# A two-block layer on one core: the memory's products ahead of the first output gate, other order of softmaxes and norms, first tile in halves, one lift ahead of the turned scan output

### What does this kernel compute?

```python
h = modulate(rms_norm(x, g_mix), sh_m, sc_m)
qa, ka, va, qm, km, vm, og, ig, fg = split(h @ w_in)
attn = dilated_attention(rms_norm(qa) * scale, rms_norm(ka), va)    # softmax over 256 keys
qm, km = silu(causal_short_conv([qm, km]))
log_i, log_f = ig + b_i, log_sigmoid(fg + b_f)
# memory (mLSTM), all 256 tokens at once in the kernel; b = cumsum(log_f), m = running maximum
d = exp(b[t] - b[s] + log_i[s] - m[t])            # for s <= t
s_qk = (qm @ km.T) * d
hm = (s_qk @ vm) / max(abs(sum_s(s_qk)), exp(-m))
hm = sigmoid(og) * rms_norm(hm)
x = x + gt_m * (concat(attn, hm) @ w_out)
x = x + gt_f * ((silu(h2 @ w_gate) * (h2 @ w_up)) @ w_down)         # h2 = modulate(rms_norm(x))
```

### What was edited?

The first tile is loaded as two transfers of 1 MB, and the products of token block 0 with it run over the first four chunks for pieces 0 and 2 before they wait for the second transfer. ScalarE waits for the small constants after its first square and not ahead of it. In the first block the third lift of the attention output stands ahead of the transposes of the scan output. In the second mixer the two output gate products stand later, the memory's products wait for two heads at a time and stand ahead of the second gate, and the order of the softmaxes, sums, divisions, rsqrts, tanhs and table loads on VectorE and ScalarE differs.

```diff
--- before.py
+++ after.py
@@ -155,8 +155,8 @@
     for n in range(1, LEVELS):
         i, h = (n - 1) // 2, (n - 1) % 2
         p += [(f"in_g{i}", h)] + level(n)
-    p += [("in_g3", 1), ("g_O", 0), ("g_O", 1), ("up_att", 0), ("up_att", 1), ("g_OT", 0), ("g_OT", 1)]
-    p += [("up_att", 2), ("up_att", 3), ("up_hg", 0), ("up_hg", 1), ("up_hg", 2), ("up_hg", 3)]
+    p += [("in_g3", 1), ("g_O", 0), ("g_O", 1), ("up_att", 0), ("up_att", 1), ("up_att", 2), ("g_OT", 0), ("g_OT", 1)]
+    p += [("up_att", 3), ("up_hg", 0), ("up_hg", 1), ("up_hg", 2), ("up_hg", 3)]
     p += [("out0", 0), ("out1", 0)]
     p += half("n2T", 0) + [("out0", 1), ("peer_q0", 0, 0), ("keys", 0, 0, 0), ("peer_q0", 0, 1), ("keys", 0, 0, 1), ("out1", 1)]
     p += [("peer_q1", 0), ("peer_q2", 0), ("keys", 0, 1), ("keys", 0, 2)] + half("n2T", 1)
@@ -168,10 +168,9 @@
     p += half("n3T", 1) + [("ple0", 1), ("ple1", 1), ("in2_q", 0), ("in2_k", 0)] + half("n4T", 1)
     p += [("in2_v", 0), ("in2_q", 1), ("in2_k", 1), ("in2_v", 1)] + cols("in2_qm") + cols("in2_km")
     p += [("d_qT", b) for b in range(NB)] + [("d_kT", b) for b in range(NB)] + [("if_parts",), ("in2_vm", 0), ("in2_if",)]
-    p += [("d_S", 0, i, g) for i in range(2) for g in range(2)] + [("in2_vm", 1), ("in2_og", 0)]
-    p += [("d_S", 1, i, g) for i in range(2) for g in range(2)]
-    p += [("m_cols",), ("m_M", 0), ("m_M", 1)] + [("m_S", h) for h in range(GH)] + [("in2_og", 1)]
-    p += [("m_num", b, i) for b in range(NB) for i in range(2)]
+    p += [("d_S", 0, i, g) for i in range(2) for g in range(2)] + [("in2_vm", 1), ("m_cols",), ("m_M", 0), ("m_M", 1)]
+    p += [("d_S", 1, i, g) for i in range(2) for g in range(2)] + [("m_S", h) for h in range(GH)] + [("in2_og", 0)]
+    p += [("m_num", b, i) for b in range(NB) for i in range(2)] + [("in2_og", 1)]
     p += [("d_PT", 0, 0, q) for q in range(2)] + [("d_PT", 1, sb, q) for sb in range(NB) for q in range(2)]
     p += [("d_Y", 0), ("d_Y", 1), ("catT", 0)]
     p += [("out2_0", 0), ("catT", 1), ("out2_1", 0), ("out2_0", 1)] + half("n5T", 0)
@@ -356,7 +355,7 @@
         c_landed, home_landed, if_landed, gates_out = (
             sem(n) for n in ("c_landed", "home_landed", "if_landed", "gates_out"))
         x_landed = [sem(f"x_landed{b}") for b in range(NB)]
-        zeros_made = sem("zeros_made")
+        zeros_made, first_half = sem("zeros_made"), sem("first_half")
         ident_landed, const_landed, lane_landed = sem("ident_landed"), sem("const_landed"), sem("lane_landed")
         keys_landed = sem("keys_landed")
         rows_landed, mask_landed, pT_landed = sem("rows_landed"), sem("mask_landed"), sem("pT_landed")
@@ -441,11 +440,16 @@
                     wait_product(sp, "g_A", 0, 1)
                     sp.dma_start(subkeys, a["subkeys"]).then_inc(keys_landed, 16)
                 slot = n % W_SLOTS * TILE
+                if n == 0:
+                    t = wring[:, 0:TILE].rearrange("p (c n) -> p c n", c=k)
+                    rows_ = a[src][0:D, :].rearrange("(c p) n -> p c n", p=P)[:, :, c0:c0 + w]
+                    sp.dma_start(t[:, 0:4], rows_[:, 0:4]).then_inc(first_half, 16)
+                    sp.dma_start(t[:, 4:8], rows_[:, 4:8]).then_inc(tile_landed[0], 16)
+                    sp.dma_start(x[:, 1, :], a["x"][P:S, :]).then_inc(x_landed[1], 16)
+                    continue
                 sp.dma_start(wring[:, slot:slot + k * w].rearrange("p (c n) -> p c n", c=k),
                              a[src][r0:r0 + k * P, :].rearrange("(c p) n -> p c n", p=P)[:, :, c0:c0 + w])\
                   .then_inc(tile_landed[n % W_SLOTS], 16)
-                if n == 0:
-                    sp.dma_start(x[:, 1, :], a["x"][P:S, :]).then_inc(x_landed[1], 16)
                 if n == 1:
                     sp.dma_start(gains[:, :], a["gains"]).then_inc(rows_landed, 16)
                     sp.dma_start(const[:, 0:C_IDENT], a["const"][:, 0:C_IDENT]).then_inc(const_landed, 16)
@@ -599,7 +603,17 @@
                         begin(name, h)
                         last.then_inc(product_done, 1)
 
-            by_block("in_hf", 0, hT)
+            first_tile = wring[:, 0:TILE].rearrange("p (c n) -> p c n", c=KD)
+            pe.wait_ge(first_half, 16)
+            for pieces, halves in (((0, 2), (0, 1)), ((1,), (0, 1)), ((3,), (0, 1))):
+                for c0 in halves:
+                    if c0:
+                        tile("in_hf", KD, 512)
+                    for n in pieces:
+                        o = ps[:, BANK[("in_hf", n // 2)], n % 2 * S:n % 2 * S + P]
+                        for c in range(4 * c0, 4 * c0 + 4):
+                            nc.tensor.matmul(o, first_tile[:, c, n * P:(n + 1) * P], hT[:, c, 0:P], start=(c == 0),
+                                             stop=(c == KD - 1), skip_group_check=True)
             pe.wait_ge(h_ready, 2)
             turn("n1T", h_t, [1])
             wait_turned("n1T", [1])
@@ -669,13 +683,13 @@
                 wait_moved(pe, "a_Y", b)
             lifted("up_att", 0)
             lifted("up_att", 1)
+            lifted("up_att", 2)
             for b in range(NB):
                 pe.wait_ge(g_out, b + 1)
                 o = begin("g_OT", b)
                 for c in range(4):
                     last = nc.tensor.transpose(o[:, c * P:(c + 1) * P], o_t[:, b, c * P:(c + 1) * P], ident)
                 last.then_inc(product_done, 1)
-            lifted("up_att", 2)
             lifted("up_att", 3)
             for b in range(NB):
                 wait_moved(pe, "g_OT", b)
@@ -906,9 +920,6 @@
 
             scored(0)
             by_rows("in2_vm", hT2, blocks=[1])
-            by_rows("in2_og", hT2, blocks=[0])
-            scored(1)
-
             pe.wait_ge(m_rows, 1)
             o = begin("m_cols")
             for n, row in enumerate((5, 7)):
@@ -923,15 +934,15 @@
                                             const[0:GH, C_SEL + (2 * i + g) * P:C_SEL + (2 * i + g + 1) * P],
                                             gl[0:GH, 6, :], start=True, stop=True)
                 last.then_inc(product_done, 1)
+            scored(1)
             pe.wait_ge(qkm_ready, 1)
             for h in range(GH):
                 o = begin("m_S", h)
                 nc.tensor.matmul(o[:, 0:S], qkm[:, 4 + h, 0:P], qkm[:, h, :], start=True, stop=True)
                 nc.tensor.matmul(o[:, S:S + P], qkm[:, 4 + h, P:S], qkm[:, h, P:S], start=True, stop=True)\
                   .then_inc(product_done, 1)
-            by_rows("in2_og", hT2, blocks=[1])
-
-            pe.wait_ge(m_A, GH)
+            by_rows("in2_og", hT2, blocks=[0])
+
             pe.wait_ge(m_ones, NB)
             for b in range(NB):
                 wait_moved(pe, "in2_vm", b)
@@ -939,12 +950,15 @@
                 def pair(s_b, h):
                     return DT0[:, h, b * P:(b + 1) * P] if s_b == 0 else DT1[:, h, :]
                 for i in range(2):
+                    pe.wait_ge(m_A, 2 * i + 2)
                     o = begin("m_num", b, i)
                     for h in (2 * i, 2 * i + 1):
                         for s_b in range(b + 1):
                             last = nc.tensor.matmul(o[:, h % 2 * (P + 1):(h % 2 + 1) * (P + 1)], pair(s_b, h),
                                                     vm[:, s_b, h, :], start=(s_b == 0), stop=(s_b == b))
                     last.then_inc(product_done, 1)
+
+            by_rows("in2_og", hT2, blocks=[1])
 
             def probs_turned(b):
                 pe.wait_ge(d_normed, b + 1)
@@ -1067,6 +1081,8 @@
 
                 n = norm_stat(k, b)
                 link(nc.scalar.activation(h_t[:, b, :], x[:, b, :], ACT.Square, accum_out=stat(ms, n)))
+                if (k, b) == (0, 0):
+                    act.wait_ge(lane_landed, 16)
                 link(nc.scalar.activation(stat(lnms, n), stat(ms, n), ACT.Ln, bias=eps, scale=1.0 / D))
                 nc.scalar.activation(stat(rstd, n), stat(lnms, n), ACT.Exp, scale=-0.5).then_inc(rstd_ready, 1)
 
@@ -1082,7 +1098,6 @@
                              src=ps[:, o, :].rearrange("p (c t) -> p c t", c=4))
 
             log_and_exp()
-            act.wait_ge(lane_landed, 16)
             for b in range(NB):
                 act.wait_ge(x_landed[b], 16)
                 rms(0, b)
@@ -1309,8 +1324,6 @@
                   .then_inc(emptied("in2_og", b), 1)
 
             probs(0)
-            og_tanh(0)
-            probs(1)
             move(mcols, "m_cols", n=16)
             wait_moved(act, "m_cols")
             link(nc.scalar.activation(emt, mcols[:, 8:16], ACT.Exp, scale=-1.0))
@@ -1319,17 +1332,21 @@
                 nc.scalar.activation(DT0[:, h, :], DT0[:, h, :], ACT.Exp, bias=mcols[:, h:h + 1])
                 nc.scalar.activation(DT1[:, h, :], DT1[:, h, :], ACT.Exp, bias=mcols[:, GH + h:GH + h + 1])\
                   .then_inc(m_Dexp, 1)
+            probs(1)
+            og_tanh(0)
+            log_and_exp()
+            rsqrt(M_STAT)
+            rsqrt(M_STAT + 1)
+            exp_and_tanh()
```

(16 more changed lines are left out.)

### Where does the old version spend its time?

How to read it: one execution, slowest core, us unless ns; L and a number is a source line. 1 busy time by engine, 2 the same in 40 slices (tenths; PEclk the granted TensorE clock), 3 DMA queues, 4 the chain that set the end, 5 groups by cost and what they waited for, 6 DMA issues and landing times.

```text
span 1344.4 us, 12494 instructions
## 1 busy us (share of the span) xinstructions
PE 1220.1 (91%) x4454; PEld 735.7 (55%) x4454; DVE 789.9 (59%) x1878; ACT 229.8 (17%) x592; POOL 319.9 (24%) x276
## 2 busy tenths in 40 slices
PE   8999999978988989678889896888999999999998
PEld 7767987654544544233333342333457559888743
DVE  3766874569675877777786775656357752220101
ACT  2133210121111111112211112112201421000000
POOL 0100000124544444354545444452000000000000
PEclk9999999989989999888899999999999999999999
DMA  8441656399999999999999999999656634575540
GB/s 308 149 165 63 250 203 227 143 396 399 395 420 421 422 414 420 417 421 403 419 422 420 422 395 421 421 421 389 243 204 242 206 115 147 190 238 146 188 156 31
DMA packets 92732, 399.16 MB, mean 297 GB/s; under 512 B 6464, under 2 KB 9920, under 8 KB 59776
## 3 DMA queue, kind: packets, MB, share of 16 engines
q0 software_dynamic: 37440, 270.30, 48.9%
q1 hardware_dynamic: 55232, 128.08, 27.1%
HBM read 397.30 MB, written 1.06 MB: 296 GB/s over the span
## 4 chain that ended last, share of the span: by engine, by line
PE 57%; DMA 23%; DVE 14%; ACT 2%; issue 2%; POOL 1%; SPq 0%; DVEq 0%; ACTq 0%
DMA big<-in_peer_uv,idx_t 20%; PE ps L526 16%; PE ps L771 11%; PE ps L514 10%; DVE big L1824 6%; PE ps L1030 6%; PE ps L596 3%; PE ps L992 2%; PE ps L664 2%; DMA wring<-in_w_in 1%; PE ps L715 1%; DMA wring<-in_peer_wq 1%; PE ps L693 1%; PE ps L574 1%; POOL big L1397 1%
## 5 line engine op out<-in xcount | busy, mean ns | idle before, releaser
L771 PE MATMUL ps<-big,rows 128*128 128x512 f32 x1024 | 488.8, 634 | 101.4 <-ACT rows L1196 101.3
L771 PEld LDWEIGHTS ps<-big,rows 128*128 128x128 f32 x1024 | 202.6, 203 | 370.2 <-issue 370.2
L1397 POOL DMA_INDIRECT big<-in_peer_uv,idx_t x256 | 308.5, 1205 | 392.2 <-PE ps L771 332.7
L1824 DVE CUSTOM_DVE_ANT_0 big<-big 128x1024 f32<-128x1024 f32 x256 | 307.8, 1224 | 142.0 <-DMA big<-in_peer_uv,idx_t 138.9
L526 PE MATMUL ps<-big,wring 128*128 128x256 f32 x1088 | 236.8, 379 | 0.0
L526 PEld LDWEIGHTS ps<-big,wring 128*128 128x128 f32 x1088 | 206.0, 190 | 28.0 <-issue 0.5
L514 PE MATMUL ps<-wring,big 128*128 128x512 f32 (+1 forms) x336 | 140.0, 573 | 0.0
L514 PEld LDWEIGHTS ps<-wring,big 128*128 128x128 f32 x336 | 63.0, 190 | 70.5 <-issue 68.2
L1190 ACT ACTIVATE small<-small 128x4 f32<-128x4 f32 (+2 forms) x68 | 14.0, 205 | 500.6 <-DVE small L1829 491.7
L1196 ACT ACTIVATE rows<-const,small 128x128 f32<-128x128 f32 x256 | 82.2, 390 | 20.3 <-DVE small L1833 18.8
L1030 PE MATMUL ps<-wring,big 128*128 128x512 f32 x176 | 75.7, 592 | 0.0
(11 more groups left out here) (246 smaller groups left out, 932.4 us busy)
## 6 DMA issues: line engine op xcount, KB each, us to landing
wring<-in_w_in SPq DMA_DIRECT2D x17, 2048.0 KB, 10.2
wring<-in_w_ada SPq DMA_DIRECT2D x10, 2048.0 KB, 7.7
wring<-in_w_gate SPq DMA_DIRECT2D x5, 2048.0 KB, 7.9
wring<-in_w_up SPq DMA_DIRECT2D x5, 2048.0 KB, 13.1
wring<-in_w_down SPq DMA_DIRECT2D x5, 2048.0 KB, 8.2
wring<-in_w_out SPq DMA_DIRECT2D x4, 2048.0 KB, 9.0
wring<-in_peer_wq SPq DMA_DIRECT2D x4, 2048.0 KB, 7.9
big<-in_peer_uv,idx_t POOLq DMA_INDIRECT x256
```

The source lines that it names most:

```text
L771: last = nc.tensor.matmul(banks[h], diag[:, k % DIAGS, :], v_part[:, ring_at(k), h * 512:(h + 1) * 512], start=False, stop=(k % SLOTS == S ...
L1397: pool.indirect_dma_start(pair_ring[:, ring_at(k), :], None, a["peer_uv"], bass.IndirectOffsetOnAxis(idx_t[:, k:k + 1], 0))\
L1824: nc.vector.tensor_tensor_reduce(u_part[:, ring_at(k), :], u_part[:, ring_at(k), :], h_t[:, b, :], 1.0, 0.0, ALU.mult, ALU.add, a_dot[:, i ...
```

### What were the times without the change?

| | before |
|---|---|
| time, median of 3 (lowest to highest) | 1347.11 us (1346.61 to 1347.72) |
| the profiled execution's own time | 1346.32 us |
| its span | 1344.4 us |
| TensorE (PE) busy | 1220.1 us, 91% |
| VectorE (DVE) busy | 789.9 us, 59% |
| ScalarE (ACT) busy | 229.8 us, 17% |
| bytes moved by DMA, mean rate | 399.16 MB, 297 GB/s |
| chain that ended last | PE 57%, DMA 23%, DVE 14%, ACT 2%, issue 2%, POOL 1% |
| of it the gather of expert rows | 20% |

### Faster or slower?

New time over old: 0.9962, so close to no change.

| | before | changed |
|---|---|---|
| median of 5 runs (lowest to highest) | 1347.72 us (1346.61 to 1352.26) | 1342.42 us (1340.36 to 1345.62) |
| ratio to before, 95% interval | | 0.9962 (0.9945 to 0.9980) |
| the profiled execution's own time, its span | 1346.32, 1344.4 us | 1344.49, 1342.6 us |

The change makes the kernel 5.3 us faster by the medians, 2.7 to 7.4 us by the interval. The time of before rests here on five runs, two more than in the first table. In the experiments it is the median of 16 runs, 1347.81 us (1345.11 to 1351.33). The profiled execution of before is faster than that kernel's median, and that of the changed kernel is the second slowest of its five, so the two spans differ by 1.8 us only. The traces are therefore read stage by stage and not by their ends.

A forecast was written before the change was run, and what follows sets the result against it. The prediction took TensorE, or a chain ending on it, to set the end in three stretches: start -1.0 and -0.8, lift -1.9, mixer +2.4, sum -1.3 us, giving 1345.8 us, range 1342.0 to 1349.3.

The forecast's parts named there:

- Start, overlap: First tile's products: with halves, eight of 64 matmuls run before the second half lands; gain 1.0 us.
- Start, clock: First tile's products: less idle time may keep the clock above 0.50, up to 1.6 us more, taken at one half.
- Lift: Turned scan output: a 3.45 us lift ahead covers its 0.30 and 1.40 us waits for VectorE; gain 1.9 us.
- Mixer: Second mixer: memory's products lose their 2.07 us wait, but ScalarE moves probabilities later; loss 1.1 us, likely 1.3 more.
- The gather swallows the early gains: Gather's 630 us of transfers: part of the strongest way to slower, with low clocks, 1349.9 us; slower given 0.12.

### Why was the prediction right in its range and its sum too small?

The forecast was 1345.8 us, within 0.2% of before as the likeliest case (0.60), range 1342.0 to 1349.3. Measured: 1342.42 us, in the range but 0.38% faster, which had been given 0.28. It lies only 0.4 us above the lower end, and two of the five executions (1340.36 and 1341.47 us) lie under it, so that the range held with some luck. The sum had the right sign and was too small: -1.3 us, where the traces give -3.7 and the medians -5.3. All four terms were off to the same side. The main cause of the outcome is that the start and the lift remove waits of TensorE, and that at the start TensorE's clock stays at full speed. The kernel with these two parts alone, without the new orders in the second mixer, took 1341.22 us against 1347.81, ratio 0.9947 (0.9934 to 0.9961). The start alone took 1343.57 us, ratio 0.9961 (0.9948 to 0.9974).

- **Start, overlap: mis-sized.** The products on the first half of the tile run ahead of the second half. This was put at 1.0 us: eight matmuls of 138 ns ahead of the second half. The row counts instructions, and each of these float32 products is two of them, 64 for 32 products. Eight products are sixteen instructions, 2.2 us at the slow clock and 1.9 at the full one. The second half had landed when they were done. The group of 64 began 2.15 us earlier, at 8.88 instead of 11.03 us, and took 7.57 us, 0.16 more than the 7.41 it takes at full clock with the tile whole. Overlap gives 2.0 us.
- **Start, clock: mechanism right, put at half.** The clock was taken as worth up to 1.6 us with an even chance. Four idle products in the old wait, with nothing else changed, kept the clock at 1.00, shortened the first products from 8.82 to 7.41 us, and brought the kernel to 1346.27 us from 1347.81. In the changed kernel the early products do the same. Start in all: 3.4 us, where 1.8 were forecast.
- **Lift: right.** A lift of the attention output fills two waits for VectorE ahead of the turned scan output. Forecast 1.9 us, 2.1 us in the traces (from the start's gain of 3.39 to 5.53 us at the merged output product). Not seen: the two waits that it fills can lower the clock. With the start alone changed, the clock fell to 0.54 behind them, and the lifts took 1.7 us longer. That is one of three profiles with these waits.
- **Mixer: right in kind, a little too dear.** Forecast was a loss of 1.1 us as ScalarE waits for the second rsqrt and a table load, and 1.3 us by a low clock: 2.4 us. TensorE's idle time ahead of the attention's products was forecast at nearly 5 us and measured 3.73. The attention's products of token block 1 began 0.37 us later, measured from the gather's end (147.00 against 146.63 us), and took 3.42 instead of 1.99 us, 1.43 us more. Together 1.8 us. The first term had two errors. Its addends are wrongly summed: 1075.2 and 0.5, 1.3, 0.6 and 3.1 make 1080.7 and not 1080.9, so by its own rows it was 0.9. And VectorE's second divided block was done at 1071.03 us, which is 1074.65 when moved by the 3.62 us between the two gathers' ends, and not at 1075.2. The table load took 1.28 us; the Trainium skill (ScalarE: Activation LUTs, What ACT_TABLE_LOAD costs) has the same figure of about 1283 ns. It adds a drain of about 1380 ns for every switch, which this trace doesn't show: the load starts 0.02 us behind the activation ahead of it, and the tanh starts at 1072.81 us, 0.02 us behind the load's end.
- **Mixer, what of it is ScalarE's order.** With ScalarE's moves put back ahead of the memory's two rsqrts and all else changed, the kernel took 1341.44 us, 1.0 us under the changed one, and the attention's products of token block 1 began 1.1 us earlier (145.86 us behind the gather's end). In that execution the clock had fallen to 0.50 on the memory's scores and had made the second gate's product 1.6 us later, so that the order on ScalarE is, by estimate, worth more: up to the whole 1.8 us. The medians alone cannot tell: 1341.22 us with the old orders in the mixer and 1342.42 with the new ones have overlapping intervals.
- **The gather swallows the early gains: not seen in the times.** From its first sums to the load that follows it, it took 643.95 us before and 646.16 in the changed kernel's profile, but 643.86, 644.38, 644.92 and 645.68 in four kernels with parts of the change or with idle products, whose gains ahead of it were 1.3, 4.8, 5.7 and 2.3 us. The changed kernel, with the largest gain ahead of it (5.8 us), has the longest stretch, but a gain of 5.7 us went with 644.92 and one of 2.3 us with 645.68. That a part is lost is not ruled out. The times speak against a large loss: the kernel with start and lift alone led by 5.7 us ahead of the gather and is 6.6 us faster by the medians.

With the terms as the traces have them, -3.4 - 2.1 + 1.8 = -3.7 us. The medians say -5.3, with an interval of -7.4 to -2.7, which holds the sum. What the other 1.6 us are stays open. Clock drops worth 1.6 to 1.7 us that some profiles have and others have not, such as the one behind the old waits at the lift or the one on the memory's scores, are of that size, but how often each kernel has them wasn't measured.

### What carries over to other kernels?

Count what a row counts before multiplying by it: here 64 instructions were 32 products, and the overlap was twice what was forecast. The waits of TensorE here, of 1.4 to 2.9 us, cost their own length and, when the clock fell behind them, 1.4 to 1.8 us more on the work that followed. So such waits are worth filling with real work that is ready, or even with idle products if the next work is critical. When independent work is pulled ahead to remove one wait, look at what it used to cover. With the second gate's product ahead of the probabilities, TensorE had 3.73 us of idle while these were made ready, and the low clock behind it. And before a difference between two single profiles is put down to an edit, compare the clock of the stretches that the edit does not touch: a drop of 1.6 us there hid, by the estimate, more than half of what the order on ScalarE was worth.

### What did the runs show of the hardware?

The clock fell to half speed behind short idle times, and not always behind the same one: 1.40 us of idle behind 0.32 us a little earlier led to 0.54 from 199 to 202 us with the start alone changed, and to no drop before (0.30 and 1.40 us, 1.00 throughout) or with the idle products (0.51 and 1.40 us). With four small idle products in the wait for the first tile, TensorE was busy for 2.96 of the 4 us from 7 to 11 us and the clock stayed at 1.00 behind it, where it had been busy for 1.15 us and the clock fell to 0.50.

The clock also fell with no idle time ahead. In three of the six profiles (the start alone changed, start and lift changed, and the changed kernel with ScalarE's moves ahead of the memory's rsqrts) it went to 0.50 for about 2 us where the memory's scores are formed, though TensorE had been busy without a break for at least 9 us; in the last of them for 14.00 of 14 us from 1030 to 1044 us and 2.00 of 2 in each window up to 1052. Just ahead of the drop it ran products over 4 rows and over 64 rows. Before, idle products and changed ran the same products at 1.00. It made the stretch 1.6 us longer, and what decides when it comes stays open.

Two transfers of 1 MB in place of one of 2 MB cost nothing that shows in three of four profiles (changed, start alone, start and lift). In the changed kernel with ScalarE's moves ahead of the rsqrts, the second landed later: the first 16 instructions began at 8.89 us and the other 48 at 11.51 us, so the start gave 2.7 us there and not 3.4.
